# Expert weights of the middle rounds read as whole matrices, two experts to a ring slot

### What is the reference?

```python
def run_block(args):
    tok, e = args
    xb = h_pad[tok]
    return (jax.nn.silu(xb @ w_gate_e[e]) * (xb @ w_up_e[e])) @ w_down_e[e]
# w_gate_e, w_up_e: (2, 32, 1024, 512); w_down_e: (2, 32, 512, 1024): 2 MiB for each matrix of an expert
```

### Which lines change?

From the second round to the last but one, a chunk now holds a whole matrix of two experts instead of half a matrix of four: two DMAs of 2 MiB with 16 KB per partition, and each adds 32 to the semaphore where four added 16 each. TensorE waits for both chunks of a matrix, runs its 64 matmuls with all contraction blocks in one loop, and raises `s_ex_used` by 2 at the end. The first round's chunks and the last round's keep the old layout and the old order. For this the first pair's two rounds and the gate of the following round are written out ahead of TensorE's loop, which runs one time less. Nothing in the dense stage's code differs.

```diff
@@ -301,6 +301,15 @@
 
         flat, at = (work, i * CHUNK_N) if i < 3 else (ring_flat, 0)
         return [flat[:, at + j * PIECE:at + (j + 1) * PIECE] for j in range(TILES)]
+
+    def whole_pieces(i):
+
+        flat, at = (work, i * CHUNK_N) if i < 3 else (ring_flat, 0)
+        return [flat[:, at + j * 2 * PIECE:at + (j + 1) * 2 * PIECE] for j in range(2)]
+
+    def whole_block(i, j, b):
+
+        return whole_pieces(i + j // 2)[j % 2][:, b * 512:(b + 1) * 512]
 
     def weight_block(i, j, b):
 
@@ -646,6 +655,13 @@
                     sp.dma_start(pieces[j], chunk_rows(n, experts[j], 0, PIECE)
                                  ).then_inc((sem or s_ex[n % RING]).sem, 16)
 
+            def load_whole_chunk(n, experts):
+
+                matrix = (w_gate, w_up, w_down)[n % 6 // 2]
+                for place, j in zip(whole_pieces(n % RING), (n % 2 * 2, n % 2 * 2 + 1)):
+                    sp.dma_start(place, one(matrix, experts[j]).rearrange("l p n -> (l p) n")
+                                 ).then_inc(s_ex[n % RING].sem, 32)
+
             first = [[L * E + TILES * r + j for j in range(TILES)] for r in range(2)]
 
             def planned(g, r):
@@ -674,7 +690,10 @@
                 if n == CHUNKS - 1:
 
                     sp.wait_ge(s_units.sem, L + 1)
-                load_expert_chunk(n, first[n // 6], (2, 3) if n == 5 else range(TILES))
+                if n < 6:
+                    load_expert_chunk(n, first[0], (2, 3) if n == 5 else range(TILES))
+                else:
+                    load_whole_chunk(n, first[1])
                 if n == 5:
                     sp.sem_inc(s_ex[1].sem, 64)
             with sp.Fori(0, n_pairs - 2) as g:
@@ -683,12 +702,12 @@
                     if n % 6 == 0:
                         experts = planned(g + 1, n // 6)
                     sp.wait_ge(s_ex_used.sem, CHUNKS * prev + (n + CHUNKS - 3))
-                    load_expert_chunk(n, experts)
+                    load_whole_chunk(n, experts)
 
             experts = planned(n_pairs - 1, 0)
             for n in range(6):
                 sp.wait_ge(s_ex_used.sem, CHUNKS * next_to_last + (n + CHUNKS - 3))
-                load_expert_chunk(n, experts)
+                load_whole_chunk(n, experts)
             experts = planned(n_pairs - 1, 1)
             for n in range(6, CHUNKS - 1):
                 sp.wait_ge(s_ex_used.sem, CHUNKS * last + (n - 2))
@@ -1315,15 +1334,36 @@
                 last.then_inc(s_hg_p.sem, 1)
                 pe.wait_ge(s_hg.sem, gg + (r + 2))
 
-            def expert_round(pp, gg, r):
-
-                for n in range(6 * r, 6 * r + 2 * r):
-                    chunk_loaded(pp, n)
-                    in_chunk(n)
+            def whole_in(pp, n):
+
+                chunk_loaded(pp, n)
+                chunk_loaded(pp, n + 1)
+                for k in range(KT):
+                    for j in range(TILES):
+                        last = mm(ps[CAP * j:CAP * (j + 1), 6 + n % 6 // 2, :], xgT[:, k, CAP * j:CAP * (j + 1)],
+                                  whole_block(n % RING, j, k), start=(k == 0), stop=(k == KT - 1))
+                last.then_inc(s_ex_used.sem, 2)
+
+            def whole_down(pp, n):
+
+                chunk_loaded(pp, n)
+                chunk_loaded(pp, n + 1)
+                for k in range(FT):
+                    for f in range(2):
+                        for j in range(TILES):
+                            last = mm(ps[CAP * j:CAP * (j + 1), 4 + f, :], hgT[:, k, CAP * j:CAP * (j + 1)],
+                                      whole_block(n % RING, j, 2 * k + f), start=(k == 0), stop=(k == FT - 1))
+                last.then_inc(s_ex_used.sem, 2)
+
+            def expert_round(pp, gg, r, first=False):
+
                 pe.wait_ge(s_hg.sem, gg + (r + 1))
-                for n in range(6 * r + 2, 6 * r + 4):
-                    chunk_loaded(pp, n)
-                    in_chunk(n)
+                if first:
+                    for n in (2, 3):
+                        chunk_loaded(pp, n)
+                        in_chunk(n)
+                else:
+                    whole_in(pp, 6 * r + 2)
 
                 pe.wait_ge(s_sel.sem, gg + (r + 1))
                 pe.wait_ge(s_ye.sem, gg + (r + 1))
@@ -1333,9 +1373,12 @@
                 turned_act(gg, r)
 
                 pe.wait_ge(s_xg.sem, gg + L + (r + 2))
-                for n in range(6 * r + 4, 6 * r + 6):
-                    chunk_loaded(pp, n)
-                    down_chunk(n)
+                if first:
+                    for n in (4, 5):
+                        chunk_loaded(pp, n)
+                        down_chunk(n)
+                else:
+                    whole_down(pp, 6 * r + 4)
 
             pe.wait_ge(s_sel0.sem, L + 1)
             gather().then_inc(s_ga0.sem, 1)
@@ -1352,15 +1395,20 @@
             pe.wait_ge(s_ex[1].sem, 192 * base + 32)
             pe.wait_ge(s_ex0.sem, 48 * (L + 1))
             in_chunk(1, block=early_block)
-            with pe.Fori(0, n_pairs - 1) as g:
-                pp = base + g
+            expert_round(base, 2 * base, 0, first=True)
+            round_start(2 * base, 1)
+            whole_in(base, 6)
+            expert_round(base, 2 * base, 1)
+            round_start(2 * base, 2)
+            whole_in(base + 1, 0)
+            with pe.Fori(0, n_pairs - 2) as g:
+                pp = base + 1 + g
                 expert_round(pp, 2 * pp, 0)
                 round_start(2 * pp, 1)
+                whole_in(pp, 6)
                 expert_round(pp, 2 * pp, 1)
                 round_start(2 * pp, 2)
-                for n in range(2):
-                    chunk_loaded(pp + 1, n)
-                    in_chunk(n)
+                whole_in(pp + 1, 0)
             pp, gg = last_pair, 2 * last_pair
             expert_round(pp, gg, 0)
             round_start(gg, 1)
```

### Where does the old version spend its time?

How to read it: one execution, slowest core, us unless ns; L and a number is a source line. 1 busy time by engine, 2 the same in 40 slices (tenths; PEclk the granted TensorE clock), 3 DMA queues, 4 the chain that set the end, 5 groups by cost and what they waited for, 6 DMA issues and landing times.

```text
span 1726.6 us, 18648 instructions
## 1 busy us (share of the span) xinstructions
PE 1418.1 (82%) x7664; PEld 810.7 (47%) x7664; DVE 402.1 (23%) x783; ACT 221.7 (13%) x420; POOL 20.4 (1%) x24
## 2 busy tenths in 40 slices
PE   7999999998656765769989999999976656766697
PEld 6756888853212221223376578887522212212233
DVE  3453614133000000001144526141420000000012
ACT  1122311120000000000222232111200000000002
POOL 0001000000000000000000010000000000000000
PEclk9999999999888887889999999999988888878899
DMA  7342043499999999999632421425999999999992
GB/s 261 124 146 98 11 151 132 140 418 390 421 422 422 422 422 422 422 422 421 266 146 98 147 98 49 147 98 211 379 422 421 422 422 422 422 422 422 423 419 114
DMA packets 96502, 502.25 MB, mean 291 GB/s; under 512 B 7939, under 2 KB 10501, under 8 KB 47029
## 3 DMA queue, kind: packets, MB, share of 16 engines
q1 hardware_dynamic: 95924, 498.79, 71.4%
q0 software_dynamic: 512, 2.56, 0.4%
HBM read 500.27 MB, written 1.05 MB: 290 GB/s over the span
## 4 chain that ended last, share of the span: by engine, by line
PE 57%; DMA 29%; SPq 9%; DVE 2%; issue 1%; ACT 1%; DVEq 1%; ACTq 0%
PE ps L1105 10%; PE ps L771 9%; DMA ring<-in_w_up_e 9%; DMA ring<-in_w_down_e 9%; DMA ring<-in_w_gate_e 9%; SPq L646 8%; PE ps L1281 6%; PE ps L792 5%; PE ps L1124 5%; PE ps L1208 3%; PE ps L1290 3%; DMA work<-in_w_down_e 2%; PE ps L1389 2%; PE ps L1439 2%; PE ps L1269 1%
## 5 line engine op out<-in xcount | busy, mean ns | idle before, releaser
L1281 PE MATMUL ps<-work 128*32 128x512 f32 x1448 | 228.8, 784 | 165.8 <-DMA work<-in_w_up_e 81.9
L1462 ACT ACTIVATE work<-ps 128x512 f32<-128x512 f32 (+3 forms) x200 | 104.8, 551 | 1117.8 <-PE ps L1311 417.0
L1281 PEld LDWEIGHTS ps<-work 128*32 128x32 f32 x1448 | 55.3, 139 | 332.5 <-issue 165.8
L1105 PE MATMUL ps<-hT,ring 128*128 128x256 f32 x768 | 170.1, 380 | 0.0
L771 PE MATMUL ps<-ring,hT 128*128 128x512 f32 (+2 forms) x448 | 162.7, 518 | 0.7 <-ACT work L1462 0.7
L1105 PEld LDWEIGHTS ps<-hT,ring 128*128 128x128 f32 x768 | 144.9, 190 | 20.5 <-issue 1.4
L1807 DVE SCALAR_TENSOR_TENSOR work<-work,ps 128x512 f32<-128x512 f32 (+1 forms) x44 | 32.4, 736 | 500.4 <-ACT work L1462 500.4
L1281 PE MATMUL ps<-ring,work 128*32 128x512 f32 x576 | 94.9, 819 | 56.5 <-DMA ring<-in_w_gate_e 30.6
L1290 PE MATMUL ps<-work 128*32 128x512 f32 x832 | 94.2, 595 | 25.3 <-ACT work L1462 13.1
L771 PEld LDWEIGHTS ps<-ring,hT 128*128 128x128 f32 x448 | 79.2, 190 | 74.1 <-issue 72.1
L792 PE MATMUL ps<-hT,ring 128*128 128x256 f32 x384 | 85.6, 385 | 1.6 <-DVE hT L1800 1.6
(11 more groups left out here) (291 smaller groups left out, 1124.2 us busy)
## 6 DMA issues: line engine op xcount, KB each, us to landing
work<-in_w_down_e SPq DMA_DIRECT2D x96, 1024.0 KB, 26.6
work<-in_w_gate_e SPq DMA_DIRECT2D x92, 1024.0 KB, 26.0
work<-in_w_up_e SPq DMA_DIRECT2D x88, 1024.0 KB, 26.5
ring<-in_w_in SPq DMA_DIRECT2D x26, 2048.0 KB, 7.9
ring<-in_w_up_e SPq DMA_DIRECT2D x40, 1024.0 KB, 26.6
ring<-in_w_gate_e SPq DMA_DIRECT2D x32, 1024.0 KB, 26.0
ring<-in_w_down_e SPq DMA_DIRECT2D x24, 1024.0 KB, 26.4
ring<-in_w_o SPq DMA_DIRECT2D x4, 2048.0 KB, 7.7
```

Of the source, the lines that this page charges most:

```text
L1105: last = mm(ps[:, i, b * SEQ:(b + 1) * SEQ], w[:, k, c0:c0 + P], hT[:, k, :], start=(k == 0), stop=(k == KT - 1))
L1281: last = mm(ps[CAP * j:CAP * (j + 1), bank, :], xgT[:, 4 * half + k, CAP * j:CAP * (j + 1)], block(n % RING if slot is None else slot, j, ...
L1462: return nc.scalar.activation(*args, **kw)
```

### How long did it take before?

| | before |
|---|---|
| time, median of 3 runs | 1728.69 us (1727.43 to 1729.2) |
| profiled execution: time, span | 1728.38 us, 1726.6 us |
| TensorE matmul busy | 1418.1 us (82%) |
| DMA: bytes, packets, mean | 502.25 MB, 96502, 291 GB/s |
| chain that ended last: PE, DMA, SP's queue | 57%, 29%, 9% |
| one round: last up chunk starts; scatter starts; transposes end | 569.05; 574.07; about 582 us |
| the same round: first down chunk starts, second down chunk starts | 582.77; 588.96 us |

### What was expected?

It took the expert stages to be bound by the DMA stream of weights; 9.5 us saved by 16 KB rows, with no gap from paired slots, gave 1719 us, range 1714 to 1728.

### Did it help?

Change in run time: -0.5%.

| | before | after |
|---|---|---|
| time, median | 1728.95 us (6 runs, 1727.09 to 1732.01) | 1720.15 us (6 runs, 1717.75 to 1721.57) |
| profiled execution: time, span | 1728.38, 1726.6 us | 1720.45, 1718.6 us |
| DMA: bytes, packets | 502.25 MB, 96502 | 502.36 MB, 75771 |
| TensorE matmul busy | 1418.1 us | 1372.2 us |
| chain that ended last: PE, DMA, SP's queue | 57%, 29%, 9% | 58%, 34%, 2% |

The ratio is 0.995, 95% interval 0.9939 to 0.996: 8.8 us faster, within the forecast range of 1714 to 1728. Of the 20,731 packets that are gone, 18,432 are rows; the rest goes with the 144 DMAs that are gone (5634 packets under 512 B, where there were 7939). The 0.11 MB more are fetched instructions, not weights.

The account below looks back on a forecast made before the run.

Parts of the forecast that it names:

- the stage is bound by the stream of weights: Expert stages: from 550 to 630 us DMA engines fully busy at 422 GB/s, TensorE only 50.32 of 80 us.
- about 10 ns per row do not scale with its length, worth 12 us: Middle rounds: 160.6 ns per 4 KB against 310.6 per 8 KB; 18,432 fewer rows over 16 engines save 12 us.
- the 16 KB rows of the PLE gate say 8: Expert-stage gate rows landing within about 1632 to 1642 us: stretch at 427 GB/s, which at full length would save 8 us.
- 9.5 taken: Gain assumed for longer rows in the middle rounds, with estimates of 12 and 8 us: 9.5 us.
- slots come free in pairs, but the queue never runs dry: Middle rounds: pair lands in about 20 us, 64 matmuls take 12; 8 us still to come at refill, no gap.
- where about 7 were forecast: Down pair, delayed by 8.6 us of scatter, gather and transposes: released some 7 us before the queue would run dry.
- the slower outcome of 1743 us: Late release and issue empty the queue 2 us in each of 12 middle rounds, costing 24 us; slower given 0.09.
- 64 matmuls take 12 us: TensorE's work on one landed pair in the middle rounds: 12 us; a chunk's 32 matmuls took 6.02 us before.
- the down pair starts about 1 us after its landing: After the up pair, 8.6 us of scatter, gather and transposes delay the down pair to about 1 us after landing.

### Why was the prediction right?

**The main cause.** The expert stages are bound by the stream of weights through the DMA engines, and each row that an engine moves costs about 9 ns beside its bytes. The change made 36,864 rows of 8 KB into 18,432 of 16 KB, with the same weights moved, and that is the gain: the expert stages of the two layers became 9.4 us shorter together. Two kernels show it: each is the changed kernel, still with one DMA of 2 MiB for each matrix, but with a partition's 16 KB laid down in two places of 8 KB, or in four of 4 KB. With rows of 16, 8 and 4 KB the middle rounds ran at 428, 422 and 409 GB/s, and the kernel took 1720.15, 1729.84 and 1752.63 us. From these rates a row takes one of the 16 engines 612.5, 310.6 and 160.2 ns. From 4 to 8 KB it grows by 150.4 ns and from 8 to 16 KB by 301.9, twice as much, so 8.7 to 9.8 ns do not grow with the row; the rates are whole numbers, which leaves these good to a nanosecond or so. The times say about the same without the rates: the first 18,432 rows more cost 9.7 us and the next 36,864 cost 22.8, so 8.4 and 9.9 ns a row on its engine. Both kernels cut the row only where it is laid down; a source cut alone was not tried.

The 150.4 ns for 4 KB are 436 GB/s over 16 engines, the rate without the fixed part. The Trainium skill, "DMA: Bandwidth & Descriptors", section "Where 436 GB/s comes from", gives 435 GB/s as the ceiling of the fabric, with which the traces agree, and says that loads from HBM are bound lower, at about 358, which the rates of 409 to 428 here contradict. Its section "Why small descriptors are slow (HBM only)" speaks of about 3 cycles per packet, worked out with a 256-byte example; at the page's 850 MHz that is an estimate of 3.5 ns. The runs agree that the cost is fixed per row, but measure about 9 ns, and show that it still decides half a per cent at 8 KB.

**That the stage is bound by the stream of weights.** Right. The DMA share is 1.01 in the middle rounds of both kernels. TensorE's busy time fell from 50.32 to 44.26 us in the same 80 us, and that brought nothing by itself: a kernel with the changed waits and releases in pairs, but two DMAs of 8 KB rows for each matrix, had 44.98 and took 1731.07 us, no faster than the kernel before.

**That about 10 ns per row do not scale with its length, worth 12 us; that the 16 KB rows of the PLE gate say 8; 9.5 taken.** Right, and close. It used rows that the kernel before already had in three lengths: 4 KB in the last chunk, 8 KB, and 16 KB for the PLE gate. The two expert stages became 4.7 us shorter each, 9.4 together. That it came so close is in part luck, because the stretches it read were short. The last chunk lands at 838.3 and takes some 10 us, so the first of the two 4 us stretches began about 2 us before its rows. The stretch at 427 GB/s, from 1626 to 1638 us, covers little more than half of the time in which the gate's rows land; from 1632 to 1642 us the same trace shows 434 GB/s, from which the same sum would have given 20 us. The 327 us at 428 GB/s after the change are what sizes the term.

**That slots come free in pairs, but the queue never runs dry.** Right. The changed kernel's trace, in order of time, shows TensorE's starts (PE; with the idle time before and what ended it), some of the weight loads that go ahead of its matmuls (PEld), and SyncE's issues of the loads into the freed slots (SPq):

```profile
547.22 1.07 PE L1343 MATMUL ps<-work 128*32 128x512 f32 x2 [12.49 <-DMA ring<-in_w_gate_e]
...
556.46 0.83 SPq L662 DMA_DIRECT2D work<-in_w_down_e  x2
...
557.46 0.83 SPq L662 DMA_DIRECT2D ring<-in_w_down_e  x2
...
566.81 9.62 PE L1343 MATMUL ps<-work 128*32 128x512 f32 x64 [10.41 <-DMA work<-in_w_up_e]
...
570.19 0.23 PEld L1343 LDWEIGHTS ps<-work 128*32 128x32 f32 x4 [0.62 <-issue]
571.05 0.23 PEld L1343 LDWEIGHTS ps<-work 128*32 128x32 f32 x4 [0.62 <-issue]
...
572.81 0.14 PEld L1343 LDWEIGHTS ps<-work 128*32 128x32 f32 x4 [0.29 <-issue]
573.24 0.14 PEld L1343 LDWEIGHTS ps<-work 128*32 128x32 f32 x4 [0.29 <-issue]
...
576.63 2.10 SPq L662 DMA_DIRECT2D work<-in_w_gate_e  x4
...
586.39 0.62 PE L1354 MATMUL ps<-work 128*32 128x512 f32 x2 [2.06 <-DMA ring<-in_w_down_e]
```

Pairs land 19.6 us apart (547.2, 566.8, 586.4). The refill behind the gate pair is issued by 558.3, 8.5 us before the next landing; that behind the up pair by 578.7, 7.7 us before; that behind the down pair by 595.4, 10.6 us before the landing at 606.0, where about 7 were forecast. So there is no gap, and the slower outcome of 1743 us, which needed 2 us of empty queue in each round, did not come about.

**The step that was mis-sized: that 64 matmuls take 12 us, so that the down pair starts about 1 us after its landing.** The 64 of the up pair took 9.6 us, and TensorE was ready 2.06 us ahead of the down pair. The 12 us doubled a group of 32 that took 6.02 us at a granted clock of 0.60 of full speed, most of it at the lower of TensorE's two levels (1.2 GHz). In the burst of 64, which came after 10.4 us of idle time, groups of four start about 0.85 us apart at first and 0.43 us apart later; the granted clock is 0.50 from 567.0 to 571.5 us and 1.00 from 572.5 to 576.0, the higher level (2.4 GHz). So the second half of this burst was the faster one, and doubling the first half was too much. The slip cost the sum nothing, as TensorE isn't what ends the wait.

**What the sum left out.** From the end of the first layer's expert stage to the start of the second's, 1.4 us were given back. The chain of waits shows one stretch of the dense stage, 128 matmuls of the first projection, that took 27.89 us before and 29.65 after:

```profile
873.34 27.89 PE ps L792 x128
```

```profile
868.78 29.65 PE ps L811 x128
```

The windows over the end of the PLE stage and the start of those matmuls, before and after:

```profile
862.00:880.00 18.00, 12.03 (x51) 9.57 (x51) 7.99 (x12) 7.11 (x13) 0.55 (x1) 0.91 0.44 168
```

```profile
858.00:876.00 18.00, 12.03 (x44) 9.56 (x43) 8.00 (x12) 7.11 (x13) 0.55 (x1) 0.72 0.45 169
```

The granted clock is 0.91 against 0.72 of full speed, with the same busy time. In both, TensorE idles 5.19 us between its last PLE matmul and the first transpose, and the transposes run at the lower level (0.51 and 0.50). In the kernel before, the clock is back when the 128 matmuls start (0.95 from 872 to 876 us); in the changed one the first 3.2 us of them still run at the lower level (0.50 from 868 to 872), and half of that is about the time lost. What sets the moment is not shown. The two kernels that load the middle rounds in DMAs of 1 MiB (the one before, and that with 8 KB rows in two DMAs for each matrix) took 27.89 us for this stretch, and the three with DMAs of 2 MiB 29.65, 30.14 and 30.00, with rows of 16, 8 and 4 KB. So it does not go with row length, or with the pairs alone; with one profiled execution of each, whether it goes with the size of the DMAs or by chance stays open.

### What carries over to other kernels?

Where the DMA share is at 1 and stays there, look at how long a run lands in one place, not at the number or size of the DMAs: here each row cost about 9 ns on its engine, 3% of an 8 KB row, and a source that is whole in memory did not help when it was laid down in two places. Before giving up finer waits for longer rows, check the refill against the next landing; 8 us in hand were enough. A kernel that already moves rows of two lengths with the DMA engines busy all the time tells the price of a row before anything is built, but only roughly from stretches of a few microseconds.

### What did the runs show that was not expected?

SyncE's queue was 9% of the chain before and 2% after. Before, an issue of 1 MiB took about 2 us in the middle rounds (four took 10.09 us at one point); after, four issues of 2 MiB take 2.1 us together. That looks like a gain and is none: with each matrix laid down in two places of 8 KB, four 2 MiB issues took 2.95 us, SyncE's queue was 3% of that kernel's chain, and it took 1729.84 us. The DMA engines were busy all the while (share 1.01), so here the time of an issue delayed nothing. That a long issue waits for room in the queue would fit, but no run shows it.
